# The first block's LN1 transposes placed between the last gates, with four ring slots in v's columns

## The chip, the cores and the metric

One Trainium2 chip, eight cores. Each core runs the same program on its own prompt (2048 tokens) and on 16 of the 128 sample tokens. A core has TensorE (PE), VectorE (DVE), ScalarE (ACT), GpSimd (POOL), SyncE (SP, which only issues transfers here) and 16 DMA engines. The metric is the device time of the slowest core, in microseconds (us); the median of the runs before the change is 996.44 us (995.63 to 1018.81, 3 runs).

## What is computed

One decoder layer. Cut to what matters:

```python
z = x @ w_in + b_in                         # ssm input 512 | u 512 | v 512 | gate_a 1024 | gate_b 1024
y_a = glu(gelu(s5(u_a)))                    # state space mixer, 512 wide
y_b = u * spatial_mix(layer_norm(v))        # gated mixer, 512 wide
merged = sigmoid(gate_a) * (y_a @ w_branch_a) + sigmoid(gate_b) * (y_b @ w_branch_b)
x1 = layer_norm(ALPHA * x + merged @ w_out + b_out)                   # LN1
ff = square(relu(x1 @ w_up + b_up)) @ w_down + b_down                 # 1024 -> 4096 -> 1024
ple = sigmoid(x1 @ w_ple_gate + b_ple_gate) * (p @ w_ple)
x2 = layer_norm(ALPHA * x1 + ff + ple)                                # LN2
```

## The kernel before

The kernel writes every engine's instructions by hand, in order, with counting semaphores between them (`wait_ge`). A key such as `at("pe", "b", m, u)` is the count that PE has reached when the named piece is finished.

**Gates.** The 2064 tokens of a core are cut into five units u of 512, 512, 512, 264 and 264 columns. The eight 128-row pieces m of `merged` each need two gates per unit. A gate is `gate_in` (8 matmuls of `xJ` with a piece of w_in, into bank `PS[i % 2]`) and `gate_out` (4 matmuls of `vb` or `yT` with w_branch_b or w_branch_a, into bank `PS[2 + i % 2]`). "b" is the gate with `vb`, "a" the one with `yT`. ACT takes the tanh of the first bank into `sig`, DVE multiplies (`mgt`) and adds (`merged`). `GATE_ORDER` ends with u = 1, 2, 3, 4 and, for each, m = 4 to 7; I write (m, u) for such a pair. `gate_in` of gate i waits for ACT's gate i-2, and `gate_out` for DVE's product i-2.

**LN1 of block 0.** Tokens are processed afterwards in four blocks of 512, 512, 512 and 528. Behind u = 1 PE also does `w_out` of block 0; DVE does its statistics, and in u = 2 and 3 the normalisation, one step of the generator `norm0` behind each pair of gates. The result goes in bf16 into the columns of block 0 in `merged` (named x1b there; four pieces c of 128 tokens). The fourth piece is written behind DVE's part of (7, 3).

**Transposes and up projection.** `turn(bi, k)` (L1980) transposes row group k of x1b into one PSUM bank: four 128x128 transposes for block 0, eight k. ACT (even k) and DVE (odd k) copy the bank into `x1T`; these are the two functions `x1T_out`. In block 0 all eight turns stand behind the last gate (7, 4) and behind `merged` (7, 4), and use two banks by turns. Then the up projection starts: 32 row pieces `mi`, each 8 matmuls of 512 columns, so a group of four pieces (cg) is 32 matmuls and uses 1024 KB of w_up. ACT's relu writes `rl`, which lies over `sig`.

**Ring.** Weights of up and down come from bf16 copies in DRAM (`sc_w_up`, `sc_w_down`), which POOL's casting transfers made earlier. SP loads them by `load_group` into nine ring slots of 256 KB, four slots to a group. Load n goes to slot n % 9, so loads 0 to 8 fill the ring, and load n from 9 on waits until PE has finished the group that used its slot. SP's queue holds, in this order: loads 0 to 7, `bdn` (512 KB), `strm1_0` (a 512 KB piece of x_tok for block 1), a 512 KB piece of `Wpg`, load 8, loads 9 to 11, another x_tok piece, loads 12 to 15, and so on. Before load 0 SP waits for "a" (7, 4), the last gate of all, and before load 7 for `merged` (7, 4), since slots 7 and 8 lie over `mgt`. POOL loads `pTb` (a casting transfer) once PE has finished up piece 3 of block 0, the last of group 0.

**Memory.** `vb` holds four rows of 2064 columns per partition, 4128 bytes each, from address YO. Slots 0 to 6 of the ring lie over it, one behind the other from YO + 640.

Of the kernel before, what the change touches and what calls it, by code (L numbers as in the profile page):

```python
# [9 lines left out]
BF16 = mybir.dt.bfloat16  # L10
# [10 lines left out]
NRING = 9  # L21
# [29 lines left out]
GATE_ORDER = [(m, u) for m in range(4) for u in range(5)] + [(m, 0) for m in range(4, 8)] + [(m, u) for u in range(1, 5) for m in range(4, 8)]  # L51

LAST = [4, 0, 1, 2, 3]
TILES = [[128] * 4, [128] * 4, [128] * 4, [128] * 4 + [16]]


# [126 lines left out]
def build(shared_shapes, core_shapes, pos):  # L183
# [12 lines left out]
    def at(*key):  # L196
        return pos.get(key, 1)
# [67 lines left out]
    rl = [sb(f"rl{i}", IO + 2048 * i, [128, 512]) for i in range(2)]  # L265
    pgt = [sb(f"pgt{i}", IO + 4096 + 2048 * i, [128, 512]) for i in range(2)]

    ring = [sb(f"ring{i}", XO + 50176 + 2048 * i if i < 7 else IO + 8192 + 2048 * (i - 7), [128, 2, 512], BF16) for i in range(NRING)]
    DO = IO + 12288
    ub = [sb("ub0", DO, [128, TT]), sb("ub1", DO + 8256, [128, TT]), sb("ub2", GO + 8192, [128, TT])]  # L270
    ub.append(ub[0])
# [79 lines left out]
    with contextlib.ExitStack() as st:  # L351
# [27 lines left out]
        def _(sp):  # L379
# [55 lines left out]
            sp.dma_start(out=g1, in_=dr["bc_g1"]).then_inc(ld_ln1, 16)  # L435
            sp.dma_start(out=b1, in_=dr["bc_b1"]).then_inc(ld_ln1, 16)

            sp.wait_ge(pe_done, at("pe", "a", 7, 4))
            gi = 0

            def load_group(last=None):

                nonlocal gi
                if last == 0:
                    sp.wait_ge(pe_done, at("pe", "xt", 3, 7))
                for i, (nm, k, c0) in enumerate(GROUPS[gi]):
                    n = FIRST[gi] + i
                    if n == 0:
                        sp.wait_ge(cast_up, 16 * 8)
                    if nm == "w_down" and gi < 16:  # L450
                        sp.wait_ge(cast_down, 16 * 16)
                    if n == 7:
                        sp.wait_ge(dve_done, at("dve", "merged", 7, 4))
                    if n >= NRING and (i == 0 or OWNER[n - NRING] != OWNER[n - 1 - NRING]):
                        sp.wait_ge(pe_done, at("pe", "group", OWNER[n - NRING]))
                    r0 = c0 // 512 * (512 if nm == "w_up" else 2048) + 64 * k
                    sp.dma_start(out=ring[n % NRING], in_=wsc[nm][r0:r0 + 128, :].rearrange("p (a n) -> p a n", a=2)).then_inc(ring_full[n % NRING], 16)
                    if last is not None:
                        kk = 8 * last + 2 * i
                        r0 = 2048 + 64 * kk  # L460
                        sp.dma_start(out=wlast[:, kk:kk + 2, :], in_=wsc["w_down"][r0:r0 + 128, :].rearrange("p (a n) -> p a n", a=2)).then_inc(ld_last[last], 16)
                gi += 1
# [166 lines left out]
        def _(v):  # L629
# [613 lines left out]
                        yield from moments(c + 1)  # L1243
                    yield from ln2_norm(bi, c)

            def x1T_out(bi):
                for k in range(1, 8, 2):
                    v.wait_ge(pe_done, at("pe", "xt", bi, k))
                    if k == 1 and bi:
                        v.wait_ge(pe_done, at("pe", "pdone", bi - 1))  # L1250
                    cp(x1T[:, k, 0:BLOCKS[bi][1]], PSH[k % 2][:, 0:BLOCKS[bi][1]])
                    dve.mark("x1T", bi, k)

            def pg_bias(bi, h, c, n):
# [22 lines left out]
            for u in range(1, 5):  # L1277
                for m in range(4, 8):
                    branches(m, u)
                    if u == 1:  # L1280
                        ln1_stats(0, m - 4)
                    else:
                        next(norm0, None)
            for _ in norm0:
                pass
            x1T_out(0)
            for bi in range(4):
                steps = ln2(bi - 1) if bi else iter(())
                join()
                j = 0  # L1290
                todo = len(TILES[bi + 1]) if bi < 3 else 0
                done = 0
                for mi in range(32):
                    for u, (t0, n) in enumerate(BUNITS[bi]):
                        v.wait_ge(act_done, at("act", "up", bi, mi, u))
                        now[0] = "side"
                        tt(hid[:, mi, t0:t0 + n], rl[j % 2][:, 0:n], rl[j % 2][:, 0:n], ALU.mult)
                        dve.mark("hid", bi, mi, u)
                        j += 1
                    now[0] = "main"  # L1300
                    next(steps, None)
                    if bi == 0 and mi in (8, 10, 12, 14):
                        residual(0, mi // 2 - 4)
                    if mi in (22, 26, 30) and done < todo:
                        pre(bi + 1, done)
                        done += 1
                for _ in steps:
                    pass
                moments1 = ln1_moments(bi + 1) if bi < 3 else iter(())
                for c in range(todo):  # L1310
                    for h in range(2):
                        wout_ev(bi + 1, c, h)
                        if (c, h) == (0, 0):
                            pre(bi + 1, 3)
                        elif (c, h) == (1, 1) and todo == 5:
                            pre(bi + 1, 4)
                        else:
                            next(moments1)
                for _ in moments1:
                    pass  # L1320
                norm = ln1(bi + 1) if bi < 3 else iter(())
                join()

                before = {(0, 0): 7, (0, 1): 2, (0, 2): 2}
                n = 0
                for (h, kg), behind in down_order(bi):
                    if (h, kg) == (0, 3) and bi < 3:
                        now[0] = "side"
                        for c in range(4):
                            down_out(bi, 0, c)  # L1330
                        now[0] = "main"
                    for x in behind.values():
                        for _ in itertools.islice(norm, before.get(x, 0)):
                            pass
                        now[0] = "side"
                        pg_bias(bi, *x, n)
                        now[0] = "main"
                        next(norm, None)
                        now[0] = "side"
                        pg_mult(bi, *x, n)  # L1340
                        now[0] = "main"
                        n += 1
                    if (h, kg) == (1, 0):
                        for _ in norm:
                            pass
                    if (h, kg) == (1, 1):
                        now[0] = "side"
                        for c in range(len(TILES[bi])):
                            ln2_stats(bi, c, 0)
                        now[0] = "main"  # L1350
                if bi < 3:
                    x1T_out(bi + 1)

            join()
            now[0] = "side"
# [36 lines left out]
        def _(s):  # L1392
# [208 lines left out]
            for u, (t0, n) in enumerate(UNITS):  # L1601
                for m in range(4):
# [5 lines left out]
                    func(sig[m][:, 0:n], PS[m][:, 0:n], AF.Tanh, bias=bhalf[:, 16 + m:17 + m], scale=0.5)  # L1608
                    act.mark("glu", u, m)
            s.wait_ge(dve_done, at("dve", "ya", 4, 3))  # L1610
            for m, u in GATE_ORDER:
                if m >= NEARLY:
                    gate(i, m, u, True)
                    i += 1
                gate(i, m, u, False)
                i += 1

            def x1T_out(bi):
                for k in range(0, 8, 2):
                    s.wait_ge(pe_done, at("pe", "xt", bi, k))  # L1620
                    if k == 0 and bi:
                        s.wait_ge(pe_done, at("pe", "pdone", bi - 1))
                    copy(x1T[:, k, 0:BLOCKS[bi][1]], PSH[k % 2][:, 0:BLOCKS[bi][1]])
                    act.mark("x1T", bi, k)

            s.wait_ge(dve_done, at("dve", "merged", 7, 4))
            x1T_out(0)
            for bi in range(4):
                j = 0
                prev = []  # L1630
# [13 lines left out]
                    func(pgt[c % 2][0:p, :], pgt[c % 2][0:p, :], AF.Tanh, scale=0.5)  # L1644
                    act.mark("pg", bi, h, c)
                if bi < 3:
                    x1T_out(bi + 1)

        @block.tensor
        def _(t):  # L1650
# [286 lines left out]
            def w_out(bi, c):  # L1937
# [3 lines left out]
                for h in range(2):  # L1941
# [10 lines left out]
                            j = mm(PS[b0 + h][0:p, :], x, w, k == 0, k == 7)  # L1952
                    done(j, "wout", bi, c, h)

            for m, u in GATE_ORDER:
                if m >= NEARLY:
                    gate(i, m, u, True)
# [3 lines left out]
                gate(i, m, u, False)  # L1961
                i += 1

                if m >= 4 and u == 1:
                    if m == 4:
                        t.wait_ge(ld_wout, 32)
# [10 lines left out]
                gi += 1  # L1977
                return [(ring[x % NRING][:, h], ring_full[x % NRING], 16 * (x // NRING + 1)) for x, h in slots]

            def turn(bi, k):  # L1980

                if k >= 2 and k % 2 == 0:
                    t.wait_ge(act_done, at("act", "x1T", bi, k - 2))
                elif k >= 2:
                    t.wait_ge(dve_done, at("dve", "x1T", bi, k - 2))
                elif bi:
                    t.wait_ge(dve_done, at("dve", "pl", bi - 1, 1, 2))
                for c, p in enumerate(TILES[bi]):
                    if k == 0:
                        t.wait_ge(dve_done, at("dve", "x1b", bi, c))  # L1990
                    j = t.transpose(PSH[k % 2][:, c * 128:c * 128 + p], x1b_half(bi, c, k // 4)[0:p, (k % 4) * 128:(k % 4) * 128 + 128],  # L1991
                                    identb[0:p, 0:p])
                done(j, "xt", bi, k)

            t.wait_ge(dve_done, at("dve", "merged", 7, 4))
            for k in range(8):
                turn(0, k)
            for bi in range(4):
                units = [(mi, u) for mi in range(32) for u in range(len(BUNITS[bi]))]
                j2 = 0  # L2000
# [155 lines left out]
```

## Time and profile before

| what | value |
|---|---|
| median of 3 runs | 996.44 us (995.63 to 1018.81) |
| profiled execution, its own time | 995.57 us |
| span of its slowest core (core 3) | 994.0 us |
| spans of the eight cores | 987.7 to 994.0 us |
| PE busy | 936.4 us, 94% of the span |
| DVE busy | 659.0 us, 66% |
| ACT busy | 320.1 us, 32% |
| moved by DMA | 133.39 MB, mean 134 GB/s |

The span runs from the first to the last instruction of the core; the time of the execution is 1.6 us above it. All times in the trace are microseconds from the start of the span. PE is the engine whose work fills the span, so what matters is where PE is idle or slow.

### The profile page before, as it was taken

To read this page: it belongs to the slowest core of one execution; us is meant where nothing else is said; L and a number is where in the kernel's file an instruction comes from. 1 tells how busy PE (TensorE), PEld (TensorE's weight loads), DVE (VectorE), ACT (ScalarE), POOL (GpSimd) and SP (SyncE) were. 2 spreads that over 40 slices of the span, in tenths; PEclk is the share of its full clock that TensorE was granted. 3 is DMA by queue.
4 is the path that set the end of the run, shared out by engine and by line. 5 is a ranking of instruction groups with operands and counts; after the bars stand their busy time and mean duration, and the time that the engine had idled before them with its cause. 6 is when DMAs were issued, how large, how long until landed. Compare 5 with 4: busy or idle time off the path is not lost.

```text
span 994.0 us, 17365 instructions; the slowest of 8 cores (987.7 to 994.0 us)
## 1 busy us (share of the span) xinstructions
PE 936.4 (94%) x5442; PEld 484.7 (49%) x5442; DVE 659.0 (66%) x1082; ACT 320.1 (32%) x482; POOL 112.7 (11%) x193
## 2 busy tenths in 40 slices
PE   3999789899999998899999999999999999999996
PEld 1455456455454447344444444444444445775443
DVE  8789768765555667356855667744867964864576
ACT  4649566666322123332001331011340002542100
POOL 2016500000200210000100200100301100100003
PEclk9999899899999999899999999999999999999998
DMA  9946697356999992887444594344692434676302
GB/s 147 191 108 83 93 117 115 64 86 107 140 121 209 115 114 26 228 222 207 107 135 99 150 272 139 98 115 96 191 287 77 127 87 107 172 235 201 92 1 88
DMA packets 66877, 133.39 MB, mean 134 GB/s; under 512 B 7971, under 2 KB 16931, under 8 KB 65510
## 3 DMA queue, kind: packets, MB, share of 16 engines
q1 hardware_dynamic: 50214, 95.38, 34.1%
q0 software_dynamic: 16576, 36.91, 28.2%
q8 instruction: 47, 0.77, 0.3%
q14 instruction: 40, 0.33, 0.1%
HBM read 156.73 MB, written 27.64 MB: 185 GB/s over the span
## 4 chain that ended last, share of the span: by engine, by line
PE 80%; DVE 7%; DMA 4%; issue 3%; ACT 3%; POOL 1%; DVEq 0%; SPq 0%; POOLq 0%; ACTq 0%
PE psa L1653 53%; PE psb L1653 25%; DMA xJ<-xT 3%; DMA ring<-sc_w_up 2%; DVE strm L660 1%; DVE lst L676 1%; PE psa L1991 1%; ACT LT L1394 1%; DVE merged L660 1%; PE psb L1688 1%; DVE strm L651 1%; DVE vb L651 1%; DVE mgt L660 1%; DVE yT L660 0%; ACT vb L1397 0%
## 5 line engine op out<-in xcount | busy, mean ns | idle before, releaser
L1653 PE MATMUL psa<-x1T,ring 128*128 128x512 bf16 (+1 forms) x1280 | 228.4, 339 | 4.9 <-DMA ring<-sc_w_up 3.4
L1653 PE MATMUL psb<-ring,hid 128*128 128x512 bf16 x896 | 201.8, 379 | 0.0
L1653 PEld LDWEIGHTS psa<-x1T,ring 128*128 128x128 bf16 x1280 | 121.6, 98 | 111.3 <-issue 11.6
L651 DVE TENSOR_TENSOR hid<-rl 128x512 bf16<-128x512 f32 (+1 forms) x160 | 93.8, 586 | 86.0 <-ACT rl L1397 83.7
L1397 ACT ACTIVATE rl<-psa,cst 128x512 f32<-128x512 f32 (+1 forms) x160 | 96.8, 605 | 140.5 <-PE psa L1653 119.2
L1653 PEld LDWEIGHTS psb<-ring,hid 128*128 128x128 bf16 x896 | 86.4, 98 | 104.1 <-issue 2.8
L1397 ACT ACTIVATE pgt<-pgt 128x512 f32<-128x512 f32 (+1 forms) x34 | 21.4, 629 | 269.1 <-DVE pgt L651 269.1
L1397 ACT ACTIVATE sig<-psa,bhalf 128x512 f32<-128x512 f32 (+1 forms) x100 | 60.4, 604 | 124.8 <-PE psa L1653 110.7
L1653 PE MATMUL psa<-xJ,Wga 128*128 128x512 bf16 (+1 forms) x320 | 63.3, 341 | 2.0 <-ACT sig L1397 2.0
L660 DVE SCALAR_TENSOR_TENSOR mgt<-sig,psa 128x512 f32<-128x512 f32 (+1 forms) x60 | 35.0, 584 | 43.7 <-PE psa L1653 35.2
L1653 PE MATMUL psa<-xJ,Wgb 128*128 128x512 bf16 (+1 forms) x320 | 63.7, 343 | 0.0
L651 DVE TENSOR_TENSOR pgt<-psa,bpg 128x512 f32<-128x512 f32 (+1 forms) x34 | 23.4, 690 | 60.2 <-PE psa L1653 59.9
L1653 PE MATMUL psa<-Wpg,x1T 128*128 128x512 bf16 (+1 forms) x272 | 62.5, 379 | 0.0
L597 POOL TENSOR_SCALAR lrs<-lmv 128x1 f32<-128x1 f32 (+1 forms) x34 | 18.2, 536 | 371.8 <-DVE lmv L680 371.8
L676 DVE BATCH_NORM_STATS2 lst<-strm 128x6 f32<-128x512 f32 x62 | 42.9, 693 | 5.1
L1653 PEld LDWEIGHTS psa<-xJ,Wga 128*128 128x128 bf16 x320 | 31.4, 98 | 27.4 <-issue 3.3
L1653 PE MATMUL psa<-Wout,merged 128*128 128x512 bf16 (+1 forms) x208 | 43.3, 379 | 1.2 <-DVE strm L660 1.0
L1653 PEld LDWEIGHTS psa<-xJ,Wgb 128*128 128x128 bf16 x320 | 31.1, 99 | 23.4 <-issue 1.9
L660 DVE SCALAR_TENSOR_TENSOR strm<-strm,lmv,bg 128x1024 f32<-128x1024 f32 x32 | 41.0, 1281 | 2.2
L1653 PEld LDWEIGHTS psa<-Wpg,x1T 128*128 128x128 bf16 (+1 forms) x272 | 25.6, 97 | 30.7
L660 DVE SCALAR_TENSOR_TENSOR pgt<-pgt,psa 128x512 f32<-128x512 f32 (+1 forms) x34 | 23.3, 684 | 23.2 <-ACT pgt L1397 23.2
L1653 PE MATMUL psa<-vb,Wpb 128*128 128x512 bf16 (+1 forms) x160 | 34.4, 337 | 3.2 <-DVE mgt L660 2.1
(221 smaller groups left out, 1167.3 us busy)
## 6 DMA issues: line engine op xcount, KB each, us to landing
ring<-sc_w_up SPq DMA_DIRECT2D x128, 256.0 KB, 4.9
ring<-sc_w_down SPq DMA_DIRECT2D x112, 256.0 KB, 4.3
sc_w_up<-w_up POOLq DMA_DIRECT2D x8, 1024.0 KB, 11.4
sc_w_down<-w_down POOLq DMA_DIRECT2D x16, 512.0 KB, 22.4
strm<-x_tok SPq DMA_DIRECT2D x16, 512.0 KB, 7.8
o_y<-strm SPq DMA_DIRECT2D x15, 512.0 KB, 5.8
wlast<-sc_w_down SPq DMA_DIRECT2D x16, 256.0 KB, 6.4
xJ<-xT POOLq DMA_DIRECT2D x3, 1024.0 KB, 25.9
```

The costliest lines, as they stand in the source:

```text
L597: pool(g.tensor_scalar(out=lrs[0:p, s_, c, 0:1], in0=lmv[0:p, s_, c, 1:2], scalar1=EPS, scalar2=None, op0=ALU.add).then_inc(pool_done, 1))
L651: did(v.tensor_tensor(out=out, in0=a, in1=b, op=op).then_inc(dve_done, 1))
L660: did(v.scalar_tensor_tensor(out=out, in0=a, scalar=s, in1=b, op0=op0, op1=op1).then_inc(dve_done, 1))
L676: did(v.bn_stats(out=out, in_=a).then_inc(dve_done, 1))
L1394: act(s.activation(out=out, in_=a, func=AF.Copy).then_inc(act_done, 1))
L1397: act(s.activation(out=out, in_=a, func=f, **kw).then_inc(act_done, 1))
L1653: return t.matmul(out, lhsT=lhsT, rhs=rhs, start=start, stop=stop, **kw)
L1688: i = t.transpose(PSH[4][:, (2 * jt + r) * 128:(2 * jt + r) * 128 + 128], LTp[:, r, q % 4, 4 * jt:4 * jt + 4, :].rearrange("p a b -> p (a ...
L1991: j = t.transpose(PSH[k % 2][:, c * 128:c * 128 + p], x1b_half(bi, c, k // 4)[0:p, (k % 4) * 128:(k % 4) * 128 + 128], identb[0:p, 0:p])
```

## The change

Three things change together.

1. The eight turns of block 0 move from behind the last gate to between the gates of u = 4: turns 0 and 1 behind (4, 4), 2 to 4 behind (5, 4), 5 to 7 behind (6, 4) (`TURNS0`). They use banks 4 to 7 in place of 0 and 1, and so each waits for the copy of the turn four before it instead of two. The copies on ACT and DVE move with them.
2. The wait of PE for `merged` (7, 4) ahead of the turns is gone; ahead of the up projection PE waits for ACT's last gate instead. ACT still waits for `merged` (7, 4) ahead of its first relu.
3. Ring slots 0 to 3 are moved within `vb` so that they cover only columns below 1536 of a row (units 0 to 2); slots 4 to 6 take the columns from 1040 up. SP waits for "b" (7, 2) before load 0 and for "a" (7, 4) only before load 4.

```diff
+TURNS0 = {4: [0, 1], 5: [2, 3, 4], 6: [5, 6, 7]}
...
-    ring = [sb(f"ring{i}", XO + 50176 + 2048 * i if i < 7 else IO + 8192 + 2048 * (i - 7), [128, 2, 512], BF16) for i in range(NRING)]
+    ring_at = [YO + 640, YO + 4160, YO + 8288, YO + 12416, YO + 6208, YO + 10336, YO + 14464, IO + 8192, IO + 10240]
+    ring = [sb(f"ring{i}", ring_at[i], [128, 2, 512], BF16) for i in range(NRING)]
...
-            sp.wait_ge(pe_done, at("pe", "a", 7, 4))
...
                     if n == 0:
+                        sp.wait_ge(pe_done, at("pe", "b", 7, 2))
                         sp.wait_ge(cast_up, 16 * 8)
+                    if n == 4:
+                        sp.wait_ge(pe_done, at("pe", "a", 7, 4))
...
-                    cp(x1T[:, k, 0:BLOCKS[bi][1]], PSH[k % 2][:, 0:BLOCKS[bi][1]])
+                    cp(x1T[:, k, 0:BLOCKS[bi][1]], PSH[k % 2 if bi else 4 + k % 4][:, 0:BLOCKS[bi][1]])
...
                     if u == 1:
                         ln1_stats(0, m - 4)
+                    elif u < 4:
+                        next(norm0)
                     else:
-                        next(norm0, None)
-            for _ in norm0:
-                pass
-            x1T_out(0)
+                        if m == 4:
+                            for _ in norm0:
+                                pass
+                        x1T_out(0, *[k for k in TURNS0.get(m, []) if k % 2])
...
+                if u == 4 and m in TURNS0:
+                    x1T_out(0, *[k for k in TURNS0[m] if k % 2 == 0])
             s.wait_ge(dve_done, at("dve", "merged", 7, 4))
-            x1T_out(0)
...
+            def turn(bi, k):
+
+                ahead = 2 if bi else 4
+                if k >= ahead and k % 2 == 0:
+                    t.wait_ge(act_done, at("act", "x1T", bi, k - ahead))
+                elif k >= ahead:
+                    t.wait_ge(dve_done, at("dve", "x1T", bi, k - ahead))
...
+                if u == 4:
+                    for k in TURNS0.get(m, []):
+                        turn(0, k)
...
-            t.wait_ge(dve_done, at("dve", "merged", 7, 4))
-            for k in range(8):
-                turn(0, k)
+            t.wait_ge(act_done, at("act", "gate", i - 1))
```

TensorE, the end of the gates and the start of the up projection. `xJ,Wgb` and `vb,Wpb` are a "b" gate, `xJ,Wga` and `yT,Wpa` an "a" gate, `identb,merged` the turns (four transposes each), `x1T,ring` the up projection. Before:

```order
424 L1653 MATMUL psa<-xJ,Wgb_190 128x264 x8
425 L1653 MATMUL psa<-vb,Wpb 128x264 x4
426 L1653 MATMUL psa<-xJ,Wga_188 128x264 x8
427 L1653 MATMUL psa<-yT,Wpa 128x264 x4
428 L1653 MATMUL psa<-xJ,Wgb_190 128x264 x8
429 L1653 MATMUL psa<-vb,Wpb 128x264 x4
430 L1653 MATMUL psa<-xJ,Wga_188 128x264 x8
431 L1653 MATMUL psa<-yT,Wpa 128x264 x4
432 L1991 MATMUL psa<-identb,merged 128x128 x32
433 L1653 MATMUL psa<-x1T,ring_103 128x512 x2
```

With the change, from the end of (4, 4) on:

```order
419 L1659 MATMUL psa<-yT,Wpa 128x264 x4
420 L1973 MATMUL psb<-identb,merged 128x128 x8
421 L1659 MATMUL psa<-xJ,Wgb_190 128x264 x8
...
424 L1659 MATMUL psa<-yT,Wpa 128x264 x4
425 L1973 MATMUL psb<-identb,merged 128x128 x12
426 L1659 MATMUL psa<-xJ,Wgb_190 128x264 x8
...
429 L1659 MATMUL psa<-yT,Wpa 128x264 x4
430 L1973 MATMUL psb<-identb,merged 128x128 x12
...
434 L1659 MATMUL psa<-yT,Wpa 128x264 x4
435 L1659 MATMUL psa<-x1T,ring_103 128x512 x2
```

The 32 transposes stand in three pieces of 8, 12 and 12 behind (4, 4), (5, 4) and (6, 4), in banks of `psb`, and the up projection follows the last gate at once.

VectorE at the same place, with the change (before, the four copies stood together behind the last `merged`):

```order
491 L664 SCALAR_TENSOR_TENSOR merged<-strm_3_199,lrs,bb_192 128x512 x2
492 L664 SCALAR_TENSOR_TENSOR mgt_97<-sig_93,psa 128x264
493 L664 SCALAR_TENSOR_TENSOR mgt_98<-sig_94,psa 128x264
494 L664 SCALAR_TENSOR_TENSOR merged<-mgt_97,mgt_98 128x264
495 L668 COPY x1T<-psb 128x512
...
499 L668 COPY x1T<-psb 128x512
...
503 L668 COPY x1T<-psb 128x512 x2
```

One copy stands behind DVE's part of (4, 4), one behind (5, 4) and two behind (6, 4). The first row is the fourth piece of x1b, for which the first turn waits.

## Rows read from the trace of the kernel before

**Rows 1.** Spans and granted clock of the cores (1 is full clock)

```profile
core 2: 993.7 us, clock 0.987
core 3: 994.0 us, clock 0.985
```

**Rows 2.** PE's waits, 396 to 470 us, core 3: total, times, longest

```profile
PE psa L1653 <- DMA ring<-sc_w_up: 1.9, 1, 1.9
PE psa L1991 <- ACT x1T L1394: 1.6, 3, 0.6
PE psa L1991 <- DVE merged L660: 1.6, 1, 1.6
```

**Rows 3.** Timeline, core 3: start, duration, instructions merged, idle before and its releaser

```profile
387.69 1.06 PE L1653 MATMUL psa<-xJ,Wgb 128*128 128x264 bf16 x8
...
388.14 0.75 DVE L660 SCALAR_TENSOR_TENSOR merged<-strm,lrs,bb 128x512 bf16<-128x512 f32 x1 [0.46 <-DVE merged L660]
...
389.58 0.61 PE L1653 MATMUL psa<-vb,Wpb 128*128 128x264 bf16 x4 [0.83 <-DVE mgt L660]
...
394.08 1.06 PE L1653 MATMUL psa<-xJ,Wgb 128*128 128x264 bf16 x8
...
396.33 0.61 PE L1653 MATMUL psa<-yT,Wpa 128*128 128x264 bf16 x4
...
396.64 0.48 ACT L1397 ACTIVATE sig<-psa,bhalf 128x264 f32<-128x264 f32 x1 [0.87 <-PE psa L1653]
...
397.07 3.63 SPq L457 DMA_DIRECT2D ring<-sc_w_up  x8
...
397.90 0.43 DVE L660 SCALAR_TENSOR_TENSOR merged<-mgt,mgt 128x264 bf16<-128x264 f32 x1
...
398.58 0.88 PE L1991 MATMUL psa<-identb,merged 128*128 128x128 bf16 x8 [1.64 <-DVE merged L660]
...
399.33 0.60 ACT L1394 ACTIVATE x1T<-psa 128x512 bf16<-128x512 bf16 x1 [2.21 <-PE psa L1991]
```

**Rows 4.** Stretches, core 3: length, busy (x instructions) PE PEld DVE ACT POOL, clock, DMA share, GB/s

```profile
370.00:378.00 8.00, 7.48 (x58) 5.33 (x56) 5.62 (x10) 2.13 (x4) 0.00 (x0) 1.00 1.01 109
...
382.00:397.00 15.00, 13.47 (x116) 10.84 (x113) 9.86 (x20) 4.69 (x10) 0.00 (x0) 1.00 0.01 2
...
397.00:413.00 16.00, 12.26 (x66) 6.27 (x67) 4.63 (x9) 4.58 (x8) 0.00 (x0) 0.79 0.82 246
...
401.00:407.00 6.00, 4.77 (x23) 2.64 (x24) 1.13 (x3) 1.35 (x3) 0.00 (x0) 0.50 0.95 277
...
407.00:408.00 1.00, 1.00 (x4) 0.34 (x3) 0.00 (x0) 0.14 (x1) 0.00 (x0) 0.72 0.93 248
...
415.00:420.00 5.00, 5.00 (x25) 2.28 (x24) 2.08 (x3) 1.88 (x4) 0.00 (x0) 1.00 0.94 188
...
423.00:424.00 1.00, 1.00 (x5) 0.48 (x6) 0.00 (x0) 0.26 (x1) 0.00 (x0) 1.00 1.04 328
```

**Rows 5.** Chain of waits in order of time, core 3: start, duration, what

```profile
404.25 8.70 PE psa L1653 x32
...
413.87 9.00 DMA ring<-sc_w_up
...
423.00 54.12 PE psa L1653 x250
```

**Rows 6.** DMA issues, core 3, issued 403.6 to 404.1 us: count, KB each, us to landing

```profile
ring<-sc_w_up SPq DMA_DIRECT2D x1, 256.0 KB, 9.6
```

**Rows 7.** Timeline of PE, core 2, the start of the up projection

```profile
405.20 16.13 PE L1653 MATMUL psa<-x1T,ring 128*128 128x512 bf16 x68 [0.90 <-DVE x1T L664]
422.39 7.93 PE L1653 MATMUL psa<-x1T,ring 128*128 128x512 bf16 x35 [1.06 <-DMA ring<-sc_w_up]
```

**Rows 8.** Timeline, core 3, turns of block 1 between down matmuls

```profile
544.29 0.61 PE L1991 MATMUL psa<-identb,merged 128*128 128x128 bf16 x8
544.74 1.89 PE L1653 MATMUL psb<-ring,hid 128*128 128x512 bf16 x8
```

More of the change, by code:

```diff
@@ L1244, in ln2, with x1T_out @@
                     yield from ln2_norm(bi, c)
-            def x1T_out(bi):
-                for k in range(1, 8, 2):
+            def x1T_out(bi, *ks):
+                for k in ks:
                     v.wait_ge(pe_done, at("pe", "xt", bi, k))
@@ L1351, in _ @@
                 if bi < 3:
-                    x1T_out(bi + 1)
+                    x1T_out(bi + 1, 1, 3, 5, 7)
             join()
@@ L1610, in _, with x1T_out @@
             s.wait_ge(dve_done, at("dve", "ya", 4, 3))
+            def x1T_out(bi, *ks):
+                for k in ks:
+                    s.wait_ge(pe_done, at("pe", "xt", bi, k))
+                    if k == 0 and bi:
+                        s.wait_ge(pe_done, at("pe", "pdone", bi - 1))
+                    copy(x1T[:, k, 0:BLOCKS[bi][1]], PSH[k % 2 if bi else 4 + k % 4][:, 0:BLOCKS[bi][1]])
+                    act.mark("x1T", bi, k)
             for m, u in GATE_ORDER:
@@ L1616, in _ @@
                 i += 1
[L1618 to L1624, printed above, removed]
+                if u == 4 and m in TURNS0:
+                    x1T_out(0, *[k for k in TURNS0[m] if k % 2 == 0])
             s.wait_ge(dve_done, at("dve", "merged", 7, 4))
-            x1T_out(0)
             for bi in range(4):
@@ L1646, in _ @@
                 if bi < 3:
-                    x1T_out(bi + 1)
+                    x1T_out(bi + 1, 0, 2, 4, 6)
         @block.tensor
@@ L1953, in w_out @@
                     done(j, "wout", bi, c, h)
+            def turn(bi, k):
[4 more added lines that the diff above has]
+                    t.wait_ge(dve_done, at("dve", "x1T", bi, k - ahead))
+                elif bi:
+                    t.wait_ge(dve_done, at("dve", "pl", bi - 1, 1, 2))
+                for c, p in enumerate(TILES[bi]):
+                    if k == 0:
+                        t.wait_ge(dve_done, at("dve", "x1b", bi, c))
+                    j = t.transpose(PSH[k % 2 if bi else 4 + k % 4][:, c * 128:c * 128 + p], x1b_half(bi, c, k // 4)[0:p, (k % 4) * 128:(k % 4) * 128 + 128],
+                                    identb[0:p, 0:p])
+                done(j, "xt", bi, k)
             for m, u in GATE_ORDER:
@@ L1978, in group @@
                 return [(ring[x % NRING][:, h], ring_full[x % NRING], 16 * (x // NRING + 1)) for x, h in slots]
[L1980 to L1993, printed above, removed]
-            t.wait_ge(dve_done, at("dve", "merged", 7, 4))
-            for k in range(8):
-                turn(0, k)
+            t.wait_ge(act_done, at("act", "gate", i - 1))
             for bi in range(4):
```

## The prediction

> **What bounds the kernel now.** I read four views. First the cores: core 3 is the slowest with 994.0 us, core 2 follows with 993.7 [rows 1]. So an edit has to help both, and it counts by the one that it helps less. Then the page: PE is busy for 94% of the span, so the time is PE's, and a gain can only come from its idle time or from its clock. Then PE's waits around the change [rows 2]: 1.6 us until `merged` (7, 4), 1.6 us in three waits for the copies on ACT, and 1.9 us later for one ring load. Last the timeline and the stretches, which give what the waits leave out.
>
> The timeline [rows 3] shows the place. The last "a" gate's four matmuls start at 396.33; in the same form 0.61 us is the modelled length, so they end at 396.94. The first up matmul starts at 404.25 [rows 5]. In these 7.3 us PE does only 32 transposes. And the clock: it stands at 1.00 through the gates, at 0.50 (1.2 GHz of 2.4) in 401 to 407, and at 0.72 in 407 to 408 [rows 4]. Before it fell, PE had done little but wait and transpose since 396.94. At full clock a matmul of 512 columns takes about 0.216 us from start to start, by the 250 in 54.12 us that follow the stall [rows 5]. Group 0 has 32 of them, 6.9 us at full clock; the chain gives it 8.70 us from 404.25 to 412.95, 1.8 us more.
>
> Next, the ring load. Load 11 is issued at 413.87, and needs 9.00 us [rows 5]. PE stands still until 423.00, 1.9 us. Core 2 stands for 1.06 us at the same place, until 422.39 [rows 7].
>
> **What the change does, part by part.**
>
> *Turns between the gates.* They add 32 transposes to PE inside u = 4. In a stream at full clock eight take 0.45 us (544.29 to 544.74 [rows 8]), so 32 take 1.8 us.
>
> *The first turn's wait.* It needs x1b's fourth piece, whose last write on DVE runs 388.14 to 388.89 [rows 3]. PE has finished (4, 4) by 387.69, where (5, 4) now starts. With 0.15 us for the semaphore the turn starts at 389.05: 1.35 us lost. Behind the waiting turn stand (5, 4) and all later gates. But before, PE lost 0.83 us inside (5, 4), waiting for DVE's product of (4, 4) [rows 3]; that product is ready at 389.4, and PE now comes there at 390.4 only, so this wait goes. The cost is 0.5 us.
>
> *The copies.* ACT's take 0.60 us [rows 3]; I count DVE's as long. In (5, 4) to (7, 4) a pair of gates costs PE 2.9 us (394.08 to 396.94), with two turns or three between 3.3 to 3.5. ACT has two tanh of 0.48 us and at most two copies in it, 2.2 us; DVE three operations of 0.43 and at most two copies, 2.5 us. Each turn waits for a copy made one pair earlier. I cost the copies at nothing; their cover is 0.8 us or more in each pair.
>
> *Sum until the up projection.* The last gate ends at 396.94 + 0.5 + 1.8 = 399.2. ACT's last tanh started 0.31 us after the matmuls of its "a" gate handed over (396.64, with `yT` matmuls until 396.94 [rows 3]), so it ends at 397.12 + 2.3 = 399.4, and the first up matmul stands at 399.5, in place of 404.25: 4.75 us sooner. With no such gap left I expect the clock to stay up, which gives 1.8 us more: group 0 ends at 406.4, in place of 412.95, **6.5 us** sooner. ACT's wait for `merged` (7, 4) costs nothing: that is over at 397.90 + 0.43 + 2.3 = 400.6 [rows 3], and the first relu is due at 401.2.
>
> The Trainium skill ("TensorE: Matmul & The Clock Gate", Part 4) says that transposes do not count as busy for the clock. By it the 1.35 us wait and the turns behind it could bring the fall into the gates. The trace shows a clock of 1.00 right behind a stall of 1.9 us [rows 4], and it fell only in the long stretch at the end of the gates.
>
> *Loads 0 to 3.* They are issued when (7, 2)'s "b" is done, near 370. The engines are full with POOL's casts until 378 (share 1.01) and idle from 382 to 397 (0.01) [rows 4]. 1 MB at 246 GB/s is 4.3 us, so they land near 383, 16 us ahead of use; the casts end 4 us later, and their data are wanted by the ring's w_down loads much later. Without the cover of the idle stretch, group 0 would wait. Cost nothing.
>
> *Loads 4 and on.* These are the price. SP issues load 4 behind "a" (7, 4), at 399.15 (397.07 less 396.94 behind the gate's end, as before), then loads 5 to 7, `bdn`, `strm1_0`, `Wpg`, load 8: 5 x 256 + 3 x 512 = 2816 KB. Group 0 now ends 6.5 us sooner, and loads 9 to 11 join this queue while it is still full. Calibration: before, 9 x 256 + 1536 = 3840 KB (3.93 MB) were issued from 397.07 on; at the 246 GB/s of 397 to 413 [rows 4] that ends at 413.1, and load 8 lands at 403.68 + 9.6 = 413.3 [rows 6]. So the engines had just run dry when load 9 came at 413.0. Now PE wants load 11 at 399.5 + 2 x 6.9 + 6 x 0.216 = 414.6. It lands
> - at the early end, if only what stands ahead of it counts, 3584 KB (3.67 MB) at 246 GB/s: 414.1, no stall;
> - at the middle, if also the next x_tok piece (512 KB) and `pTb` (256 KB), issued at the same time, share the engines, 4352 KB (4.46 MB) at 246 GB/s: 417.3, a stall of 2.7 us;
> - at the late end, the same bytes at the 188 GB/s that 415 to 420 showed with the engines 94% busy [rows 4]: 422.9.
>
> I take the middle one: before, load 11 was issued ahead of x_tok and onto idle engines and still took 9.00 us, which only sharing explains, but the rate over the whole filling was 246. The Trainium skill ("DMA: Bandwidth & Descriptors", Queues, rings and completion order) says that an engine takes turns between its queues packet by packet; by that rule `pTb`, which POOL issues, would delay load 11 though it comes later, which goes with the 9.00 us.
>
> *The sum.* Core 3 resumes at 417.4 in place of 423.00, 5.6 us sooner. Core 2 started up 0.95 us later than core 3, at 405.20, behind a wait of 0.90 us for a DVE copy, which goes [rows 7]; I leave it 0.5 us behind core 3. So it starts at 400.0, would want load 11 at 415.1, gets it at 417.8 and resumes at 417.9 in place of 422.39: 4.5 us sooner. From there on PE runs without a pause into the down projection [rows 5], and the same instructions follow. Core 2 ends at 993.7 - 4.5 = 989.2, core 3 at 988.4. The span falls by 994.0 - 989.2 = 4.8 us. The profiled execution took 995.57 us, 0.9 under the median of 996.44; a shift applies to both, so the median becomes **991.6 us**.
>
> **The rivals.**
>
> *The ring keeps up.* The early end above: no stall. Core 2 passes the place at 415.1 in place of 422.39, 7.3 us sooner: 993.7 - 7.3 = 986.4, so 996.4 - 7.6 = 988.8 us. For it: in 401 to 407 the engines moved 277 GB/s [rows 4]. Against it: 188 GB/s just when pTb and x_tok are under way.
>
> *The ring gives most of it back.* A stall of 5 to 7 us, between middle and late end: a gain of 0 to 2.5 us, 994 to 996.4 us.
>
> *Slower: the stall exceeds the gain.* With load 11 at the late end, core 2 resumes at 423.4, 1.0 us later than before. PE has then stood still for over 8 us, and the clock would be down as in 401 to 407, which costs 1.8 us. With it core 2 ends 2.8 us later and sets the span at 996.5, so the median is 2.5 us above 996.4, 998.9 us. It decides from a stall of 7.3 us on, at which core 2 resumes at 415.1 + 7.3 = 422.4. For it: the 188 GB/s, and the backlog. Against it: nobody else waits then, and the mean of the filling is 246.
>
> *The clock falls in the last gates.* If waiting and transposing there bring it to 0.50 for about the 7 us that it lasted before [rows 4], PE does half as much in them and loses up to 3.5 us: a gain of 1.3 us, 995.1 us. Against it: the waits there are 1.35 us, and a 1.9 us stall left the clock at 1.00.
>
> *It does not do what it says.* A turn that waits for a copy or a bank would show as a stall in u = 4; with the copies a pair ahead, there is no room for more than 1 us.
>
> **How the numbers follow.** Forecast 0.58 (a stall of 1.5 to 5 us); ring keeps up 0.15; most given back 0.13; clock in the gates 0.07; slower 0.05; stalls among the copies or something not seen 0.02. The range is 988.0 to 996.0: it takes in the full gain at its low end, and the given-back cases nearly to no change at its high end. Left out are the slower case and the tails. A measurement of this kernel tells about 2% from no change, 20 us. No case reaches that: not even the whole stretch of 7.3 us with the clock's 1.8. So within 2% holds 0.97 and faster and slower share the rest.
>
> **What would show it right or wrong.** PE's first turn waits 1.3 to 1.4 us for DVE; then the clock stays 1.00 from 389 to 408; the first up matmul is 2.5 to 2.7 us behind the last gate's former end (399.5 on core 3's old scale); loads 0 to 3 are issued near 370; the group of 32 after it takes 6.9 us; and a wait for a ring load of 2 to 4 us stands in group 2, on more cores than the three that had one. A first up matmul after 401, a clock below 1 ahead of it, or a ring wait above 6 us would make the prediction wrong.

## The result and the profile after

The changed kernel takes 995.28 us in the median of all 9 runs, the kernel before 996.2. In some executions of either kernel one half of the chip runs at a lower clock and takes 2% or more longer, so the ratio is taken from the others alone: 0.9977, interval [0.9966, 0.9988], which is 2.3 us faster. A second comparison gave 0.9974 [0.9964, 0.9985], 2.6 us. I had forecast 991.6 us, 4.8 us faster. About half of that came.

The profiled execution took 992.6 us; the cores, to be held against [rows 1]:

```profile
core 0: 983.1 us, clock 0.991
core 1: 991.1 us, clock 0.987
core 2: 987.6 us, clock 0.990
core 3: 987.3 us, clock 0.990
```

Core 3 fell from 994.0 to 987.3 us, core 2 from 993.7 to 987.6. But now core 1 sets the span with 991.1, and in this execution it is slower than before (987.7). Its clock is 0.987, where the others of this fence have 0.990 and 0.991. So I read the place of the change on core 3 first, then on core 1.

The timeline of core 3, most rows between the first turn and the last gate cut out (start, duration, instructions, idle before them and its releaser):

```profile
384.36 1.06 PE L1659 MATMUL psa<-xJ,Wgb 128*128 128x264 bf16 x8
...
387.37 0.33 PE L1973 MATMUL psb<-identb,merged 128*128 128x128 bf16 x3
387.82 0.75 DVE L664 SCALAR_TENSOR_TENSOR merged<-strm,lrs,bb 128x512 bf16<-128x512 f32 x1 [0.46 <-DVE merged L664]
388.72 0.44 PE L1973 MATMUL psb<-identb,merged 128*128 128x128 bf16 x5 [1.02 <-DVE merged L664]
389.00 1.06 PE L1659 MATMUL psa<-xJ,Wgb 128*128 128x264 bf16 x8
...
397.99 0.61 PE L1659 MATMUL psa<-yT,Wpa 128*128 128x264 bf16 x4
...
398.68 1.74 SPq L461 DMA_DIRECT2D ring<-sc_w_up  x4
399.14 3.18 PE L1659 MATMUL psa<-x1T,ring 128*128 128x512 bf16 x14 [0.54 <-ACT sig L1403]
```

(4, 4) starts at 384.36; in the trace of before it starts at 384.67 and ends at 387.69, where (5, 4) begins [rows 3]. The first turn does three of its transposes ahead of its wait, since three pieces of x1b are ready, and then waits 1.02 us for the fourth. The first up matmul stands at 399.14: 14.78 us behind the start of (4, 4). Before it was 404.25 - 384.67 = 19.58. That is 4.80 us gained, against 4.75 forecast.

The stretches of core 3, columns as in [rows 4]:

```profile
382.00:397.00 15.00, 13.34 (x133) 11.47 (x133) 10.36 (x21) 6.18 (x13) 0.00 (x0) 1.00 0.11 37
398.00:408.00 10.00, 9.46 (x48) 4.39 (x46) 3.85 (x7) 3.23 (x5) 0.74 (x1) 1.00 0.77 210
```

The clock stays at 1.00 among the turns and in group 0; before, it was 0.50 from 401 to 407. So both gains came on this core. Then the ring, core 3's PE:

```profile
399.14 14.56 PE L1659 MATMUL psa<-x1T,ring 128*128 128x512 bf16 x66 [0.54 <-ACT sig L1403]
414.46 0.59 PE L1659 MATMUL psa<-x1T,ring 128*128 128x512 bf16 x2 [0.76 <-DMA ring<-sc_w_up]
415.52 0.59 PE L1659 MATMUL psa<-x1T,ring 128*128 128x512 bf16 x2 [0.46 <-DMA ring<-sc_w_up]
416.53 40.30 PE L1659 MATMUL psa<-x1T,ring 128*128 128x512 bf16 x186 [0.42 <-DMA ring<-sc_w_up]
...
470.49 4.70 PE L1659 MATMUL psb<-ring,hid 128*128 128x512 bf16 x21
```

After 66 matmuls, two into group 2, PE waits for load 9, two matmuls later for load 10, two later for load 11: 1.64 us, and it goes on at 416.53, 6.5 us sooner than at 423.00 [rows 5]. The same on core 1:

```profile
400.42 14.40 PE L1659 MATMUL psa<-x1T,ring 128*128 128x512 bf16 x66 [0.54 <-ACT sig L1403]
415.36 0.59 PE L1659 MATMUL psa<-x1T,ring 128*128 128x512 bf16 x2 [0.53 <-DMA ring<-sc_w_up]
416.99 0.59 PE L1659 MATMUL psa<-x1T,ring 128*128 128x512 bf16 x2 [1.03 <-DMA ring<-sc_w_up]
418.91 41.93 PE L1659 MATMUL psa<-x1T,ring 128*128 128x512 bf16 x186 [1.33 <-DMA ring<-sc_w_up]
```

and its stretches:

```profile
414.00:418.00 4.00, 2.01 (x8) 0.45 (x6) 1.07 (x2) 0.69 (x1) 0.00 (x0) 1.00 1.05 284
418.00:420.00 2.00, 1.09 (x3) 0.44 (x4) 0.00 (x0) 0.00 (x0) 0.00 (x0) 0.70 1.09 365
420.00:422.00 2.00, 2.00 (x6) 0.76 (x5) 1.07 (x2) 0.69 (x1) 0.00 (x0) 0.50 0.99 377
422.00:424.00 2.00, 2.00 (x11) 0.80 (x9) 1.89 (x2) 0.69 (x1) 0.00 (x0) 0.94 0.48 191
```

The three waits add up to 2.89 us, and at their end the clock goes to 0.50. The next 186 matmuls take 41.93 us where core 3's took 40.30: another 1.6 us. Cores 5 and 7 show the same; the other five have waits of 0.9 to 2.5 us and keep their clock.

**The measure used below.** A core comes to (4, 4) earlier or later by some us from one execution to the next (core 1 at 383.50 before, 385.64 after), and the time is that of the slowest. So I use the length of the stretch that the change touches, from the first matmul of (4, 4) to the first of the down projection, in the mean of the eight cores: 90.58 us before (core 3: 384.67 to 476.95, 92.28), 86.89 us after (core 3: 86.13, core 1: 88.85). Core 1 shows why this is needed: its span grew by 3.4 us, though its stretch fell by 0.5. It came to (4, 4) 2.1 us later, and took 1.8 us longer from the down projection on, where the change alters nothing.

### The profile page after: what moved, and what is told of

The parts are those of the page before. It is cut to its first block, busy times and chain, and to the rows that moved or that the text cites. A ratio compares the mean times of both kernels' runs of the same rounds, so it can differ in the third digit from the quotient of the medians.

```text
span 991.1 us, 17364 instructions; the slowest of 8 cores (983.1 to 991.1 us)
## 1 busy us (share of the span) xinstructions
PE 935.8 (94%) x5442; PEld 483.9 (49%) x5442; DVE 658.9 (66%) x1082; ACT 319.8 (32%) x482; POOL 112.7 (11%) x193
## 4 chain that ended last, share of the span: by engine, by line
PE 81%; DVE 7%; DMA 4%; issue 3%; ACT 3%; POOL 1%; SPq 0%; DVEq 0%; POOLq 0%; ACTq 0%
PE psa L1659 54%; PE psb L1659 25%; DMA ring<-sc_w_up 2%; DMA xJ<-xT 1%; DVE strm L664 1%; DVE lst L680 1%; ACT LT L1400 1%; PE psb L1694 1%; DVE merged L664 1%; PE psa L1973 1%; DVE strm L655 1%; DVE vb L655 1%; DVE mgt L664 0%; DVE yT L664 0%; DVE psa L664 0%
## 6 DMA issues: line engine op xcount, KB each, us to landing
sc_w_up<-w_up POOLq DMA_DIRECT2D x8, 1024.0 KB, 12.2
```

## The experiments

My theory: the change gains 6.5 us up to the end of group 0; part of it goes to waits for loads 9 to 11, which stand in SP's queue behind 2816 KB, and where these waits are long, to a fall of the clock behind them. Rivals: only the turns, or only the ring, give the gain; the backlog does not matter, and `pTb` or the memory delays the loads; the waits of the one profile are chance.

| kernel | ratio to before | mean stretch | longest | mean ring wait | cores with clock fallen |
|---|---|---|---|---|---|
| before | 1 | 90.58 | 92.28 | 0.56 | 8 |
| turns only | 1.0007 [0.9993, 1.0022] | 90.59 | 91.72 | 4.72 | 8 |
| ring only | 1.0005 [0.9990, 1.0020] | 90.48 | 92.15 | 0.28 | 8 |
| change | 0.9977 [0.9966, 0.9988] | 86.89 | 88.85 | 1.98 | 3 |
| change again | 0.9974 [0.9964, 0.9985] | 85.88 | 90.42 | 1.29 | 1 |
| change, 1024 KB more ahead | none | 90.96 | 92.09 | 4.77 | 8 |
| change, spread | 0.9939 [0.9919, 0.9959] | 84.12 | 84.89 | 0.20 | 0 |
| change, spread again | 0.9923 [0.9905, 0.9942] | 84.13 | 85.73 | 0.21 | 0 |
| before, spread | none | 90.56 | 91.70 | 0.34 | 8 |
| change, pTb late | 0.9959 [0.9943, 0.9975] | 84.77 | 85.72 | 0.45 | 0 |
| spread and pTb late | 0.9923 [0.9902, 0.9944] | 84.77 | 86.14 | 0.78 | 0 |
| change, turns later | 0.9973 [0.9957, 0.9989] | 87.66 | 90.07 | 2.12 | 6 |

Stretch and waits are in us, from one profiled execution each; the ring wait is PE's wait for loads within the stretch. "Clock fallen" counts the cores whose granted clock went below 1 in the stretch. Where the ratio is "none", there were too few executions for one.

One more figure is used below: when loads 8 and 11 have landed, in us behind the core's first up matmul, in the mean of the eight cores (start of the issue plus its time to landing). At full clock PE comes to the first matmul that needs load 11 70 matmuls behind its start, at 15.1 us.

| kernel | load 8 | load 11 |
|---|---|---|
| before | 8.6 | 16.5 |
| before, spread | 5.1 | 16.3 |
| change, and again | 12.9, 12.1 | 17.3, 16.6 |
| change, 1024 KB more ahead | 17.6 | 20.6 |
| change, spread, and again | 7.8, 7.7 | 14.7, 14.8 |
| change, pTb late | 12.2 | 15.1 |
| spread and pTb late | 8.1 | 13.5 |

**Turns only.** The slots and SP's wait as before:

```diff
-    ring_at = [YO + 640, YO + 4160, YO + 8288, YO + 12416, YO + 6208, YO + 10336, YO + 14464, IO + 8192, IO + 10240]
-    ring = [sb(f"ring{i}", ring_at[i], [128, 2, 512], BF16) for i in range(NRING)]
+    ring = [sb(f"ring{i}", XO + 50176 + 2048 * i if i < 7 else IO + 8192 + 2048 * (i - 7), [128, 2, 512], BF16) for i in range(NRING)]
...
                     if n == 0:
-                        sp.wait_ge(pe_done, at("pe", "b", 7, 2))
+                        sp.wait_ge(pe_done, at("pe", "a", 7, 4))
                         sp.wait_ge(cast_up, 16 * 8)
-                    if n == 4:
-                        sp.wait_ge(pe_done, at("pe", "a", 7, 4))
```

> The changed kernel with the ring slots and SP's wait as before: only the turns and their copies are moved. My theory (the change gives 6.5 us up to the end of group 0, and the ring takes part of it back): loads 0 to 3 are issued at the last gate's end only, and each up piece needs all four, which took 6.4 us from the first issue before; so PE waits 4 to 6 us ahead of or inside its first up piece, the clock falls there as before, and the down projection starts 1 to 2 us sooner than in the kernel before, 2 us later than with the full change: ratio to before 0.998 to 0.999. Rival (the turns are all of the gain, the early loads nothing): as the full change, 3.7 us sooner per core.

Nothing was gained: 90.59 us. PE of core 3:

```profile
399.12 0.61 PE L1656 MATMUL psa<-yT,Wpa 128*128 128x264 bf16 x4
403.08 0.59 PE L1656 MATMUL psa<-x1T,ring 128*128 128x512 bf16 x2 [3.35 <-DMA ring<-sc_w_up]
403.84 0.59 PE L1656 MATMUL psa<-x1T,ring 128*128 128x512 bf16 x2 [0.17 <-DMA ring<-sc_w_up]
406.26 1.01 PE L1656 MATMUL psa<-x1T,ring 128*128 128x512 bf16 x2 [1.83 <-DMA ring<-sc_w_up]
```

The waits are there, 3.9 to 5.5 us in all on each core, and so is the fall of the clock. My 1 to 2 us of gain are not: what the turns no longer take, PE waits for the loads. The rival is out.

**Ring only.** The kernel before with the new slots (the lines of `ring_at` as in the change, cut here) and the new waits of SP:

```diff
...
-            sp.wait_ge(pe_done, at("pe", "a", 7, 4))
...
                     if n == 0:
+                        sp.wait_ge(pe_done, at("pe", "b", 7, 2))
                         sp.wait_ge(cast_up, 16 * 8)
+                    if n == 4:
+                        sp.wait_ge(pe_done, at("pe", "a", 7, 4))
```

> The kernel before with only the slots moved and group 0 loaded behind (7, 2). My theory: the up projection starts as before, and only the old waits for load 11 on three cores go (0.8 to 1.9 us there, 0.5 us in the mean of eight cores): ratio 0.999 to 1.000. Rival (the ring's supply is what sets the stretch, the turns nothing): 3 us or more per core.

90.48 us, 0.1 less than before, where I had expected 0.5: the waits for loads only fell from 0.56 to 0.28 us. The two halves alone give 0.0 and 0.1 us, and together 3.7 and 4.7 (two profiles): each was the cover of the other.

**The change, 1024 KB more ahead of load 8.**

```diff
             sp.dma_start(out=bdn, in_=dr["bc_bdn"]).then_inc(ld_bdn, 16)
+            sp.dma_start(out=g2, in_=dr["bc_g2"]).then_inc(ld_ln2, 16)
+            sp.dma_start(out=b2, in_=dr["bc_b2"]).then_inc(ld_ln2, 16)
...
-                    elif bi == 0 and cg == 8:
-                        sp.dma_start(out=g2, in_=dr["bc_g2"]).then_inc(ld_ln2, 16)
-                    elif bi == 0 and cg == 9:
-                        sp.dma_start(out=b2, in_=dr["bc_b2"]).then_inc(ld_ln2, 16)
```

> The changed kernel with g2 and b2 (512 KB each) loaded behind bdn instead of later: 1024 KB more ahead of load 8. My theory: at 246 GB/s load 9 to 11 land 4.3 us later, the waits in group 2 grow from 1.9 us in the mean to 6 us, and the clock falls behind them on all eight cores (1.7 us each; three cores before): the down projection starts 5 us later than with the change, at or behind the kernel before: ratio 1.000 to 1.003. Rival (the backlog does not matter): as the change.

The waits grew from 1.98 to 4.77 us, the clock fell on all eight cores, and the stretch grew by 4.1 us to 90.96: no gain over the kernel before is left. Load 8 landed 4.7 us later, load 11 3.3 us. I had expected waits of 6 us and 5 us more. Its slowest core, 2, with its PE and its stretches:

```profile
425.10 44.23 PE L1657 MATMUL psa<-x1T,ring 128*128 128x512 bf16 x188 [5.41 <-DMA ring<-sc_w_up]
```

```profile
419.00:423.00 4.00, 0.69 (x4) 0.10 (x1) 1.36 (x2) 0.69 (x1) 0.00 (x0) 1.00 1.04 242
423.00:425.00 2.00, 0.00 (x0) 0.00 (x0) 0.00 (x0) 0.00 (x0) 0.00 (x0) 0.66 1.05 388
425.00:431.00 6.00, 5.90 (x16) 2.07 (x17) 1.31 (x2) 0.69 (x1) 0.00 (x0) 0.55 0.92 363
431.00:433.00 2.00, 2.00 (x11) 0.94 (x10) 1.89 (x3) 0.69 (x1) 0.00 (x0) 1.00 0.07 26
```

The DMA engines are at full share while PE waits: the loads are late because others are served. The wait stands behind two groups of 32, so 192 matmuls follow (the trace lacks the records of four): at 0.216 us from start to start, and with the length of the last, they need 41.6 us, and they took 44.2. A wait of 5.41 us costs some 2.6 us more through the clock.

**The change, spread.** The pieces of x_tok and Wpg start behind loads 9 to 11, one behind each group, and `bpg` moves from group 6 to group 7:

```diff
-            load_x(1, 0)
-            load_pg(0)
...
-                    if bi == 0 and cg in (0, 2, 3):
-                        load_x(1, {0: 1, 2: 2, 3: 3}[cg])
-                    elif bi == 0 and cg in (1, 4, 5):
-                        load_pg({1: 1, 4: 2, 5: 3}[cg])
-                    elif bi == 0 and cg == 6:
+                    if bi == 0 and cg in (0, 1, 3, 4):
+                        load_x(1, {0: 0, 1: 1, 3: 2, 4: 3}[cg])
+                    elif bi == 0 and cg in (2, 5, 6, 7):
+                        load_pg({2: 0, 5: 1, 6: 2, 7: 3}[cg])
+                    if bi == 0 and cg == 7:
```

> The changed kernel, but SP issues strm1_0 and the first piece of Wpg behind loads 9 to 11, and the pieces of x_tok and Wpg after them one group later each, one behind each group. 1024 KB less stand ahead of load 8. My theory (the backlog ahead of loads 9 to 11 makes them late): at 246 GB/s loads 9 to 11 land 4 us sooner, the waits of 0.9 to 2.9 us in group 2 go on all cores, and with them the half-clock spell on cores 1, 5 and 7, so that the down projection starts 6 us sooner than before in the mean, 2.3 us more than with the change: ratio to before 0.994 to 0.996. Rival (pTb or the memory itself makes loads 9 to 11 late, whatever stands ahead): waits and time as with the change.

84.12 us, 6.5 less than before and 2.8 less than with the change (I had said 2.3). Load 8 landed 5.1 us sooner than with the change, but load 11 only 2.7 us: once the queue is short, loads 9 to 11 are bound by their own issue, which waits for the end of group 0. PE of core 3:

```profile
400.18 55.41 PE L1657 MATMUL psa<-x1T,ring 128*128 128x512 bf16 x256 [0.54 <-ACT sig L1401]
455.43 13.98 PE L1657 MATMUL psa<-Wout,merged 128*128 128x512 bf16 x64
```

All 256 up matmuls of the block run without a pause, at 0.216 us each. Five of the eight cores have a stretch of exactly 83.85 us, the floor of this order of work. The ratio of 0.9939 is 6.1 us. So the rival (whatever stands ahead, the loads are late) is out, and this version beats both kernels.

**The spread kernel again**, beside the one with both edits (below), to see if its ratio holds:

> The spread kernel again, beside the one with both edits. My theory: 84.0 to 84.5 us for the stretch in the mean of the cores, ring waits under 1 us on some cores, no half-clock spell; ratio 0.992 to 0.996. Rival (its first ratio was chance): ratio 0.997 as for the change.

84.13 us and 0.9923. Its one wait, 1.71 us for a load on core 6, is longer than the 1 us that I had allowed, and left that core's clock at 1.00.

**Before, spread.** The same diff on the kernel before.

> The kernel before with the new order of SP's transfers (strm1_0 and the first piece of Wpg behind loads 9 to 11) and nothing else. My theory: it removes only the old ring waits (0.56 us in the mean of the cores, 1.9 on the slowest): 90.0 us for the stretch against 90.6, ratio 0.998 to 1.000. Rival (the gain of the spread kernel comes from the new order by itself, not from its meeting the change): 88 us or less, ratio about 0.997.

90.56 us: nothing, not even the 0.6 us that I gave it, since three cores still waited for a load in group 2 (0.59 to 1.14 us). The table of landings shows why: load 8 came 3.5 us sooner, load 11 only 0.2. The fastest execution took 994.75 us, that of the kernel before beside it 994.27. The new order is worth something only where PE comes 6.5 us sooner.

**The change, pTb late.**

```diff
-            g.wait_ge(pe_done, at("pe", "up", 0, 3, 0))
+            g.wait_ge(pe_done, at("pe", "up", 0, 19, 0))
             load_p(0)
```

> The changed kernel, but POOL issues pTb once up piece 19 is done instead of piece 3, so it no longer runs beside loads 9 to 11. My theory (the 2816 KB that stand ahead of load 9 make it late): pTb is 256 KB of 4352, about 1 us; the waits in group 2 shrink from 2.0 us in the mean to 1.2 or so, some cores keep a half-clock spell; from the start of (4, 4) to the down projection 86.0 us in the mean of the cores (before 90.6, change 86.9, spread 84.1). Rival (pTb takes turns with the ring loads packet by packet and alone makes them late): waits gone, 84.1 us.

84.77 us, between my 86.0 and the rival's 84.1, and nearer to the rival. In group 2 no core waits more than 0.63 us, and the clock falls on none. Load 11 landed 1.5 us sooner than with the change again (2.2 us sooner than in its first profile), and 1.2 us sooner when `pTb` was late on top of the spread order. The 256 KB of `pTb` are 1.1 us at 246 GB/s. So about its bytes, perhaps more, is what `pTb` costs load 11; with one profile of each, whether it is more stays open. It was enough here since load 11 had been only 1.5 to 2.2 us behind PE's need at 15.1 us. And `pTb` does not delay the loads alone: with it in place, moving 1024 KB out of the way does as much. The Trainium skill ("DMA: Bandwidth & Descriptors", Queues, rings and completion order) has a DMA engine take turns between its queues packet by packet. The trace agrees with that: `pTb` is on POOL's queue, on core 3 of the change it was issued at 406.78, when 512 KB of `Wpg` and loads 8 to 10 were still under way in SP's queue, and leaving it out sped up load 11, which is on SP's queue.

The price moved, too. PE of core 6:

```profile
404.74 43.56 PE L1659 MATMUL psa<-x1T,ring 128*128 128x512 bf16 x198 [0.54 <-ACT sig L1403]
449.34 12.68 PE L1659 MATMUL psa<-x1T,ring 128*128 128x512 bf16 x58 [1.04 <-DMA ring<-sc_w_up]
```

A wait of 1.04 us stands in group 6, 9 us behind the issue of the late `pTb` (440.67).

**Spread and pTb late.** Both edits.

> Both edits on top of the change: SP's transfers spread as in the spread kernel, and pTb issued once up piece 19 is done. My theory (what stands ahead of loads 9 to 11 and what runs beside them each delay them): no ring wait in the first four groups on any core, the stretch from (4, 4) to the down projection at its floor of 83.85 us on all cores, 0.3 less than the spread kernel in the mean; ratio to before 0.993 to 0.995. Rival (pTb and the pieces of x_tok and Wpg now crowd a later group): waits of 0.3 to 1 us near 445 to 450 us, 84.1 us or more, ratio as the spread kernel.

The rival was right, with waits longer than it said. The early waits are gone on all cores, but four of the eight wait 1.0 to 2.0 us near 443 to 446 us (core 6 1.80 us), and a fifth 0.18; the mean is 84.77. No core's clock falls. That `pTb` and the pieces that the new order sends later meet there is the likely cause, but no run takes them apart. The spread kernel alone is as good (0.9923 both).

**The change, turns later.** Four turns behind (5, 4), four behind (6, 4):

```diff
-TURNS0 = {4: [0, 1], 5: [2, 3, 4], 6: [5, 6, 7]}
+TURNS0 = {5: [0, 1, 2, 3], 6: [4, 5, 6, 7]}
```

> The changed kernel with four turns behind (5, 4) and four behind (6, 4), none behind (4, 4). My theory: the 1.0 us wait for x1b goes, the old 0.5 to 0.8 us wait for DVE's product in (5, 4) comes back, the up projection starts 14.4 us behind the start of (4, 4) instead of 14.84. The ring's waits move with it, so the stretch is 0.2 to 0.5 us shorter than with the change, and the time the same. Rival (the first turn's wait is worth its whole 1.0 us): 13.8 us. Rival (copies come too late, four turns in a row): 15 us or more.

The up projection starts 14.60 us behind the start of (4, 4) on core 3, in place of 14.78. PE of core 3:

```profile
389.04 0.61 PE L1659 MATMUL psa<-vb,Wpb 128*128 128x264 bf16 x4 [0.83 <-DVE mgt L664]
...
390.84 1.06 PE L1973 MATMUL psb<-identb,merged 128*128 128x128 bf16 x16
```

The old wait of 0.83 us is back, and the 1.02 us is gone: the first turn's wait costs 0.2 us. The ratio is that of the change. But the stretch was 87.66 us in the mean, not 0.2 to 0.5 us shorter as I had expected: the ring waits were 2.12 us, and the clock fell on six cores.

**The change again.** No edit.

> The changed kernel again, beside the others of this call. My theory: 86.5 to 87.3 us for the stretch in the mean of the cores, ring waits of 1.5 to 2.5 us in group 2 and a half-clock spell behind them on two to five cores, the slowest core among them; ratio 0.996 to 0.999. Rival (the spells of the first profile were chance): none, and the ratio of the spread kernel.

Seven cores kept their clock, with waits up to 2.9 us, and one did not. I had expected two to five, and the mean wait of 1.29 us and stretch of 85.88 us are below what I expected, too. The one is the slowest of the eight, as in the first profile:

```profile
core 1: 983.8 us, clock 0.991
core 2: 993.1 us, clock 0.986
```

```profile
418.76 0.59 PE L1659 MATMUL psa<-x1T,ring 128*128 128x512 bf16 x2 [1.94 <-DMA ring<-sc_w_up]
420.30 43.62 PE L1659 MATMUL psa<-x1T,ring 128*128 128x512 bf16 x184 [0.94 <-DMA ring<-sc_w_up]
```

```profile
420.00:426.00 6.00, 5.71 (x14) 2.05 (x15) 2.71 (x3) 0.96 (x2) 0.00 (x0) 0.50 0.85 335
```

Core 2 waits 1.94 and 0.94 us. 188 matmuls follow (again four records are missing), which need 40.8 us at full clock and take 43.6: 2.9 us more, since the clock is at 0.50 until 426. Its stretch is 90.42 us, 4.5 above the mean of 85.88.

An estimate of what the fallen clock costs the span: without its 1.6 us core 1 of the first profile would end at 989.5 and still be the slowest, so the span would have fallen from 994.0 by 4.5 us, close to my 4.8, in place of 2.9. In the repeat the span would be 990.2 us in place of 993.1. Part of the first figure is chance, since core 1 was also late for other reasons.

## Why the prediction missed

*Turns, copies, first wait.* Right. The first up matmul was forecast 14.83 us behind the start of (4, 4) on core 3, and came at 14.78. The first turn's wait was 1.02 us and cost 0.2, not 1.35 and 0.5, as three of its transposes stand ahead of the wait. The copies cost nothing.

*The clock in group 0.* Right: 1.00 in place of 0.50, 1.8 us. The rule of the Trainium skill on transposes ("TensorE: Matmul & The Clock Gate", Part 4), which I weighed against it, had no effect here: the clock was 1.00 through 32 transposes, in pieces of 8, 12 and 12 between gates, and a wait of 1.02 us.

*Loads 0 to 3.* Right in place and price: issued from 369.6 on core 3, and all there 12.6 us ahead of use, where I had said 16. That they are needed was only half seen: without them the rest of the change gives nothing.

*The ring.* Right in kind and near in size. Load 11 was to land 17.8 us behind the first up matmul (417.3 against 399.5), and did at 17.3 and 16.6 in the mean of the cores. A small slip is in it: by its own shift of 2.3 us load 4 is issued at 397.07 + 2.3 = 399.4, not 399.15, and all three landings move by 0.2 us. I had a stall of 2.7 us on both cores; core 3 waited 1.64 us, core 2 2.45. Core 3 was to go on with load 11 at 417.4 and did at 416.5; core 2, forecast 4.5 us better, got 4.6 in its stretch (91.22 to 86.62); core 3, forecast 5.6, got 6.15. The waits I had not listed, for loads 9 and 10, are parts of the same lateness.

*The sum, where it failed.* I wrote "Core 2 ends at 993.7 - 4.5 = 989.2, core 3 at 988.4. The span falls by 994.0 - 989.2 = 4.8 us". Two terms of it failed. I put the clock behind a stall of 2.7 us at nothing, and charged its fall only to the rival with a stall above 7 us. The runs show falls behind waits of 2.3 us in all (cores 5 and 7), 2.89 (core 1) and 2.88 (core 2 of the repeat), which cost another 1.6 to 2.9 us, from half of the wait to all of it. And I followed the two cores that had been slowest before, where the time is that of the slowest of eight. Core 2 got its 4.6 us, but core 1, which I had not looked at, got 0.5 in its stretch and set the span. In the repeat it was core 2. The mean stretch fell by 3.7 and 4.7 us, the second near my figure, but the slowest core's span by 2.9 us in the first profile, and the ratio says 2.3. With waits short enough on all cores, as in the spread kernel, both go together: 6.5 us in the mean stretch, 6.1 us in the ratio.

*The rivals.* "The ring keeps up" gave 7.6 us; it is what the spread kernel nearly reaches. "The stall exceeds the gain" is what 1024 KB more bring about, 90.96 us against 90.58. My range of 988.0 to 996.0 held the median, but by luck: the ratio puts it at 994.1 us, where I had the case of a stall of 5 to 7 us, and the waits were 0.9 to 2.9 us.

What stays open is why some cores keep their clock behind waits of 2.5 us (core 2 of the first profile) and 2.9 (core 7 of the repeat), and others fall with 2.0 (turns later). Over the profiles of the change, its repeat and turns later, 10 of the 13 cores that waited 2.0 us or more in all fell, and none of the 11 that waited less. What is shown is that with the turns among the gates and the waits below 2.0 us, as in the spread and pTb-late kernels, none falls.

## What to carry to other kernels

When work ahead of a filling buffer gets faster, ask what the queue holds between the first load and the first refill, and move everything out of it that is not needed soon; here 1 MB of such transfers took 1.8 to 2.8 of 6.5 us in the mean of the cores. And move them only as far as it helps: load 11 gained 2.7 us at most from 1 MB less, and nothing in the kernel before, since it is issued only when a slot is free. Charge a PE stall of a few us with the clock behind it, and on eight cores with the chance that one of them gets both. Two halves of a change may each be worth nothing alone: measure them apart before you drop one.

## What the hardware did that I had not expected

- Interrupted waits lower the clock, too: 0.53, 1.03 and 1.33 us with two matmuls between each ended at 0.50 (1.2 GHz of 2.4), and so did 1.24 and 1.04 us on core 7. The sum alone does not decide: 0.47, 1.82 and 0.62 us on core 7 of the repeat left it at 1.00, as did 1.86 us in one piece before [rows 2, 4] and 1.71 us in the spread kernel.
- The price of a fall is not in proportion to the wait: 1.6 us behind 2.89 us, 2.9 behind 2.88, 2.6 behind 5.41.
- One casting transfer of 256 KB on POOL's queue brought loads on SP's queue 1.2 to 2.2 us later, about the 1.1 us of its bytes or more. As the loads were late by little more than that, leaving it out took the mean ring wait from 1.3 to 2.0 us to 0.45, where 1 MB less on SP's queue took it to 0.20.
